# Conditioning vectors in four column groups of 32, with the bias as each vector's first product

## What was changed

A vector is made in four column groups of 32 columns, each with 256 of its 1024 values, so that a product moves 256 columns where it moved 512, and there are twice as many. The bias is loaded as four rows of 256 beside the vectors, and TensorE adds it as the first product of each vector, with one row of the identity; TensorE waits for its load there, and ScalarE no longer does. ScalarE copies all 128 rows by 256 in one instruction where it took two of 32 by 512. The widening product picks one row of a group with `row_of`, in four products of 256 columns where there were two of 512. Both memsets of `vec` are gone, and so are the waits for them.

```diff
@@ bias_rows (POOL)
-                load(vec[32:P:64, i % 2, :], a["b_ada"][l, v * D:(v + 1) * D].rearrange("(s f) -> s f", s=2), ld_bias[i % 2])
-
-            pool.wait_ge(vec_clear, 1)
+                load(vec[0:P:32, 2 + i % 2, :], a["b_ada"][l, v * D:(v + 1) * D].rearrange("(s f) -> s f", s=4), ld_bias[i % 2])
+
@@ before the bias of vector 7 (POOL)
                     pool.wait_ge(w_used, BASE["ffn0"] + 3 * N_GROUPS)
-                    pool.memset(vec[:, :, :], 0.0).then_inc(vec_clear, 1)
-                    pool.wait_ge(vec_clear, 2)
                     next_bias(7)
@@ vec_row (ACT)
                 act.wait_ge(w_used, vec_used(i))
-                act.wait_ge(ld_bias[i % 2], 16 * (i // 2 + 1))
-                for s in range(2):
-                    last = act.activation(vec[64 * s:64 * s + 32, i % 2, :], ps[64 * s:64 * s + 32, VEC_BANK[i], :], ACT.Copy)
-                last.then_inc(vec_rows, 1)
+                if i >= 2:
+                    act.wait_ge(vec_wide, i - 1)
+                act.activation(vec[:, i % 2, :], ps[:, VEC_BANK[i], 0:D // 4], ACT.Copy).then_inc(vec_rows, 1)
@@ vector (PE)
-                out_ = ps[:, VEC_BANK[i], :]
+                out_ = ps[:, VEC_BANK[i], 0:D // 4]
+                if first == 0:
+                    pe.wait_ge(ld_bias[i % 2], 16 * (i // 2 + 1))
+                    for j in range(4):
+                        row = slice(32 * j, 32 * j + 1)
+                        pe.matmul(out_[32 * j:32 * j + 32, :], ident[row, row].to_broadcast([1, 32]),
+                                  vec[row, 2 + i % 2, :], start=True, stop=False, tile_position=(32 * j, 32 * j))
...
-                        for s in range(2):
-                            done = pe.matmul(out_[HD * s:HD * s + HD, :],
-                                             condT[:, 2 * q + c:2 * q + c + 1].to_broadcast([P, HD]), w[:, c, s, :],
-                                             start=q == 0 and c == 0, stop=q == KC // 2 - 1 and c == 1)
+                        for j in range(4):
+                            done = pe.matmul(out_[32 * j:32 * j + 32, :],
+                                             condT[:, 2 * q + c:2 * q + c + 1].to_broadcast([P, 32]), w[:, c, j, :],
+                                             start=False, stop=q == KC // 2 - 1 and c == 1, tile_position=(0, 32 * j))
@@ over_rows (PE)
-                for s in range(2):
-                    rows_ = slice(HD * s, HD * s + HD)
-                    last = pe.matmul(ps[:, WIDE_BANK[i] + s, :], two_rows[rows_, :].to_broadcast([HD, P]),
-                                     vec[rows_, i % 2, :], start=True, stop=True)
+                for k in range(2):
+                    for s in range(2):
+                        rows_ = slice(HD * s, HD * s + HD)
+                        last = pe.matmul(ps[:, WIDE_BANK[i] + s, k * 256:(k + 1) * 256],
+                                         row_of[rows_, k:k + 1].to_broadcast([HD, P]), vec[rows_, i % 2, :],
+                                         start=True, stop=True)
```

More of the change, by code:

```diff
@@ L227, in build @@
         vec_made = semaphore("vec_made")
-        vec_clear = semaphore("vec_clear")
         ld_bias = [semaphore(f"ld_bias{i}") for i in range(2)]
@@ L363, in build @@
         xT_lo = sb("xT_lo", [P, KC, T], F32R)
-        with nc.sbuf_tensor("vec", [P, 2, FG], F32) as vec:
+        with nc.sbuf_tensor("vec", [P, 4, D // 4], F32) as vec:
             pass
@@ L449, in build @@
         condT = sm(8)
-        two_rows = sm(1)
+        row_of = sm(2)
         ar = Cut(arena)
@@ L1106, in conditioned @@
                 if l == 0:
-                    act.wait_ge(vec_clear, 1)
                     vec_row(0)
@@ L1336, in vector @@
                     n[0] += 1
-                    w = raw[:, k % RAW, :].rearrange("p (c s f) -> p c s f", c=2, s=2)
+                    w = raw[:, k % RAW, :].rearrange("p (c j f) -> p c j f", c=2, j=4)
                     for c in range(2):
-                        for s in range(2):
-                            done = pe.matmul(out_[HD * s:HD * s + HD, :],
-                                             condT[:, 2 * q + c:2 * q + c + 1].to_broadcast([P, HD]), w[:, c, s, :],
-                                             start=q == 0 and c == 0, stop=q == KC // 2 - 1 and c == 1)
+                        for j in range(4):
+                            done = pe.matmul(out_[32 * j:32 * j + 32, :],
+                                             condT[:, 2 * q + c:2 * q + c + 1].to_broadcast([P, 32]), w[:, c, j, :],
+                                             start=False, stop=q == KC // 2 - 1 and c == 1, tile_position=(0, 32 * j))
                     done.then_inc(w_used, 1)
@@ L2349, in _ @@
             step(dve.memset(tick, 0.0))
-            dve.memset(vec[:, :, :], 0.0).then_inc(vec_clear, 1)
             dve.wait_ge(ld_ident, 16)
-            step(dve.tensor_reduce(two_rows, ident[:, 0:P:32], AX.X, ALU.add))
+            first_rows = ident.rearrange("p (s k m) -> p k s m", s=2, k=2)[:, :, :, 0]
+            step(dve.tensor_reduce(row_of, first_rows, AX.X, ALU.add))
             dve.wait_ge(cond_tr, got(cond_tr))
```

## The computation

```python
cond = jax.nn.silu(c)                                   # 1 x 1024
for l in range(2):
    mod = cond @ w_ada[l] + b_ada[l]                    # 1 x 6144, float32
    sh1, sc1, g1, sh2, sc2, g2 = jnp.split(mod, 6, axis=-1)
    h = rms_norm(x, g_norm_mix[l]) * (1 + sc1) + sh1
    ...                                                 # h @ w_in, three mixers, @ w_out
    x = x + g1 * mix
    h = rms_norm(x, g_norm_ffn[l]) * (1 + sc2) + sh2
    ...                                                 # dense layer (l = 0) or experts (l = 1)
    x = x + g2 * y
```

## Baseline

| what | value |
|---|---|
| time, median of 3 (lowest to highest) | 2428.16 us (2427.64 to 2430.68) |
| profiled execution, span | 2431.8 us |
| PE, DVE, ACT busy | 95%, 76%, 55% of the span |
| PE products of the vectors, L1340 | 384, union 91.8 us, median 592 ns each |
| granted clock 117 to 131 us, third vector before attention, layer 0 | 1.00 |
| granted clock 199 to 204 us, one slot of vector 5 | 0.56 |
| granted clock 434 to 443 us, vector 7 | 1.00 |
| granted clock 443 to 452 us, behind vector 7 | 0.65 |

### Profiler output for the unedited kernel

The page is one execution under the profiler, slowest core; times in us unless marked ns, Lnnn a source line. Parts: engine busy times, 40 slices in busy tenths (PEclk is TensorE's granted clock), DMA queues, the critical chain, the costliest instruction groups (busy, mean ns, idle before and its releaser), DMA issues.

```text
span 2431.8 us, 30442 instructions
## 1 busy us (share of the span) xinstructions
PE 2303.9 (95%) x12485; PEld 1891.5 (78%) x12485; DVE 1842.6 (76%) x2245; ACT 1327.9 (55%) x1345; POOL 34.1 (1%) x62
## 2 busy tenths in 40 slices
PE   7989999997999999999999999997979999888999
PEld 4766999656678888888888888885768997656998
DVE  4756564675789888888888888995747887775887
ACT  4333543443467777777777777774454434475432
POOL 1000000000100000000000000000000000000000
PEclk9988999997999999999999999998989999879999
DMA  9635655672589999999999999994505554402553
GB/s 342 228 133 169 222 185 181 206 251 77 168 312 373 361 347 358 366 364 345 364 373 358 338 364 370 365 352 139 167 28 175 189 190 135 149 1 91 181 189 104
DMA packets 281283, 584.43 MB, mean 240 GB/s; under 512 B 12030, under 2 KB 86892, under 8 KB 281008
## 3 DMA queue, kind: packets, MB, share of 16 engines
q1 hardware_dynamic: 277600, 572.33, 66.9%
q0 software_dynamic: 3536, 10.08, 1.3%
HBM read 581.32 MB, written 1.05 MB: 239 GB/s over the span
## 4 chain that ended last, share of the span: by engine, by line
PE 85%; DVE 8%; ACT 3%; DMA 2%; issue 1%; POOL 0%; DVEq 0%; ACTq 0%; POOLq 0%
PE ps L1287 24%; PE ps L1288 24%; PE ps L1289 24%; PE ps L1340 2%; DVE w_lo L1915 2%; DMA raw<-in_w_ada 1%; PE ps L1675 1%; PE ps L1419 1%; PE ps L1404 1%; PE ps L1442 1%; PE ps L1531 1%; PE ps L1692 1%; ACT arena L1001 1%; DVE arena L1932 1%; PE ps L1576 1%
## 5 line engine op out<-in xcount | busy, mean ns | idle before, releaser
L904 ACT ACTIVATE w_hi<-raw 128x2048 fp32r<-128x2048 f32 x500 | 948.5, 1906 | 429.7 <-PE ps L1289 322.5
L1915 DVE TENSOR_TENSOR w_lo<-raw,w_hi 128x2048 fp32r<-128x2048 f32 x500 | 1117.3, 2271 | 35.4 <-ACT w_hi L904 32.4
L1287 PE MATMUL ps<-w_hi,xT_hi 128*128 128x512 f32 (+4 forms) x1184 | 464.4, 392 | 14.8 <-DVE w_lo L1915 5.1
L1288 PE MATMUL ps<-w_lo,xT_hi 128*128 128x512 f32 (+4 forms) x1184 | 458.6, 387 | 0.0
L1289 PE MATMUL ps<-w_hi,xT_lo 128*128 128x512 f32 (+4 forms) x1184 | 458.3, 387 | 0.0
L1287 PE MATMUL ps<-xT_hi,w_hi 128*128 128x256 f32 x1056 | 299.7, 284 | 4.4 <-DVE xT_lo L1966 4.4
L1289 PE MATMUL ps<-xT_hi,w_lo 128*128 128x256 f32 x1056 | 299.6, 284 | 0.0
L1288 PE MATMUL ps<-xT_lo,w_hi 128*128 128x256 f32 x1056 | 299.5, 284 | 0.0
L1287 PE MATMUL ps<-w_hi,aT_hi 128*128 128x512 f32 (+1 forms) x744 | 287.6, 386 | 2.0 <-DVE aT_lo L2277 1.4
L1288 PE MATMUL ps<-w_lo,aT_hi 128*128 128x512 f32 (+1 forms) x744 | 287.3, 386 | 0.0
L1289 PE MATMUL ps<-w_hi,aT_lo 128*128 128x512 f32 (+1 forms) x744 | 286.8, 386 | 0.0
(11 more groups left out here) (368 smaller groups left out, 2368.3 us busy)
## 6 DMA issues: line engine op xcount, KB each, us to landing
raw<-in_moe_w_gate SPq DMA_DIRECT2D x112, 1024.0 KB, 5.7
raw<-in_moe_w_up SPq DMA_DIRECT2D x112, 1024.0 KB, 5.4
raw<-in_moe_w_down SPq DMA_DIRECT2D x112, 1024.0 KB, 5.5
raw<-in_w_ada SPq DMA_DIRECT2D x48, 1024.0 KB, 5.9
raw<-in_f_w_up SPq DMA_DIRECT2D x44, 1024.0 KB, 5.1
raw<-in_f_w_down SPq DMA_DIRECT2D x22, 1024.0 KB, 5.1
raw<-in_w_in SPq DMA_DIRECT2D x20, 1024.0 KB, 7.3
raw<-in_a_w_in SPq DMA_DIRECT2D x12, 1024.0 KB, 5.3
```

What stands on the lines that cost most here:

```text
L904: act.activation(w_hi[:, k % HI, 0:size], raw[:, r, 0:size], ACT.Copy).then_inc(ring.w_hi_ready, 1)
L1287: pe.matmul(out_, lh, rh, start=start, stop=False)
L1288: pe.matmul(out_, lh, rl, start=False, stop=False)
L1915: dve.tensor_tensor(w_lo[:, k % RAW, 0:size], raw[:, k % RAW, 0:size], w_hi[:, k % HI, 0:size].bitcast(F32), ALU.subtract).then_inc(ring.w ...
```

## Expected

TensorE was taken to bound most of the span, with a chain of waits through TensorE, w_ada arrivals, ScalarE's copy and widening in four vector stages; gains less a 3.0 us loss summed to -2.3 us: 2426 us, between 2418 and 2434.

## Measured

Change in run time: +0.50%.

The change made the kernel slower. Over ten runs of each, its median is 2441.26 us (2435.01 to 2449.05) against 2430.15 us (2426.47 to 2436.08) for the kernel before: a ratio of 1.0050, with a 95% interval from 1.0039 to 1.0060. The profiled execution spans 2436.5 us, 4.7 us more than that of before; its mean granted clock is 0.948, where it was 0.956.

A forecast was written before the change was run, and what follows sets the result against it.

The forecast's parts named there:

- Narrower products: Vector stages: with four column groups overlapping, a slot takes about 0.9 us instead of 1.77, and one copy about 0.4 us.
- The wait for vector 7: Behind the dense layer: products wait for the bias until near 440.0 us, partly at low clock; costs about 3 us.
- The third vector before each attention: Attention stages: its bias wait mostly fits in the wait for the slots; each stage gains 0.5 us.
- The start: The stage at the kernel's start, where conditioning vectors are made: a gain of 1.7 us.
- strongest case for a slower kernel: Late biases idle TensorE 5 us in three stages, clock falls low; about 2436 us; chance of over 0.2% slower 0.22.
- from the widening ahead of layer 0's output projection to the end of its dense layer: Single slot before the output projection gains 0.3 us; first dense layer's weights, asked for earlier, gain 1.2 us.
- the last vector: Last conditioning vector, whose consumer also waits for VectorE: a gain of 0.8 us.

## Looking back

### Why the prediction was wrong

The forecast was a small gain, 2426 us within 2418 to 2434; the kernel came to 2441.26 us against 2430.15, 0.50% slower. The main cause is the place of the bias: as each vector's first product it makes TensorE, which works in order, wait for a 4 KB load that is asked for only moments before. With the bias products and their wait put behind the weight slots, and every other part of the change kept, the kernel took 0.9981 of the time before; with that wait alone added to the old kernel it took 1.0077.

- **Narrower products.** The forecast was 0.9 us a slot instead of 1.77. Held: with the wait out of the way, the four slots of vector 7 took 3.66 us, 0.92 each, at the full clock. The Trainium skill, in "TensorEngine Tiling (Array Packing)", section "Theoretical Speedup", gives a tiling factor of 2 for a small dimension of up to 64 and of 4 for one of up to 32; the traces agree, as two groups took 1.77 us a slot and four groups with half the columns each took 0.92. The copy fell from 1.19 to 0.38 us, as forecast.

- **The wait for vector 7, which the forecast calls the first vector of layer 1.** The forecast named it, with the bias issued at the end of the dense layer, landing about 5.3 us later, and a cost of about 3 us. The mechanism was right and the size was not: the stage from the dense layer's last product to the widened vector went from 9.5 to 14.4 us, a loss of 4.9. The load took 4.9 us, nearly as forecast. What was mis-sized is what follows the idle time: the forecast let the clock be low for part of the slots, but they took 6.52 us, 1.63 each, nearly all at the low level (0.55 granted). The bias products themselves, 1.0 us ahead of the slots, had no term in the forecast either. With products of the identity run during the wait, the same slots took 3.66 us and the stage 11.5, so about 2.9 of the 4.9 us are clock and not delay. Putting this one wait behind its slots brought the whole kernel from 1.0050 to 1.0015 of the time before.

- **The third vector before each attention.** The forecast had the wait "mostly" fit into the time in which slots arrive, for a gain of 0.5 us in either layer. This step failed in layer 1, which lost 2.8 us; layer 0 gained 0.8 in this trace and lost 0.7 in another of the same code up to there. Even by the forecast's own rows the wait doesn't fit: asked for at 121.63 us and 5.3 us on its way, the bias lets four slots of 0.9 us end near 130.5, where the last slot's arrival at 128.44 would let them end at 129.3 (an estimate). The forecast also took the old arrivals as given. But the old kernel's first eight slots there were paced by its products, 14.31 us with no wait for a load, and a slot's next load waits for its use. With the bias behind the slots, the last slot's products of layer 0 began 20.4 us after the stage did (127.96 less 107.55), where they had begun after 22.5 (128.44 less 105.97). So the weights were ready sooner than thought, and TensorE stood in front of loaded slots for 5 us, with a clock of 0.73 behind it in layer 0 and 0.65 in layer 1. With every bias behind its slots these stages take 22.6 and 23.1 us, against 25.8 and 26.1 in the old kernel. With the third vectors' biases alone put there they take 24.0 and 26.3, with no wait for a bias but with more products at the low clock.

- **The start.** A gain of 1.7 us was forecast; the second vector's widening ended 1.2 us later than before, at 33.9 instead of 32.6 us. The granted clock from 12 to 31 us was 0.80, which had been 1.00, and the widening took 2.1 us instead of 1.13; the last slot also arrived about 1 us later. With the bias behind the slots the clock there was 0.73, so it is not the bias that lowers it. TensorE was busy for less of this stretch, 14.5 us and 12.5 with the bias behind the slots, where it had been 15.8. That this lowers the clock is not shown: in a run with the same start as the change, TensorE was busy for 14.4 us at a clock of 0.95. The last slot came late in all five kernels with four groups (29.3 to 29.6 us for its first product, against 28.3), and no run shows why.

- **The clock.** The forecast's strongest case for a slower kernel was idle TensorE, a clock at its low level, and 2436 us. That is what happened, and it costs more than that. The Trainium skill, "TensorE: Matmul & The Clock Gate", section "Loop structure matters more than you think", describes products that run cold behind a wait for DMA; the trace agrees, with slots of 1.63 us behind an idle 5.25 us and of 0.92 us where that time was filled.

What stays open: the three stages and the start add up to 8.1 us, and small gains take off a little over 1, while the two traces differ by 4.7 us and the medians by 11.1. The gains were 0.7 us from the widening ahead of layer 0's output projection to the end of its dense layer, where 1.5 were forecast, and 0.7 at the last vector, where 0.8 were. The traces do not settle the rest, because each is one execution, and stretches that the change doesn't touch differ between them too: the attention of layer 0, from its first product to the widening behind it, took 62.3 us in the old kernel's trace, 59.1 in the changed one's and 61.9 in that with the bias behind the slots.

### What to carry to other kernels

An operand that arrives late belongs at the end of an accumulation: a sum does not care about its order, and an engine that works in order does. When a wait moves from one engine to another, ask for each instance what that engine could have done meanwhile, and when the load was asked for, since the same wait cost TensorE no idle time at eight vectors here, 2.9 us at one and some 5 us at three. When an operand is read earlier than before, ask also whether it could be loaded earlier: the third vector's bias row is free once the first vector's bias products have read it, at 107.6 us before layer 0's attention, but its load still waits for that vector's widening and is issued at 120.71. No run here tried that. Price an idle TensorE with its low clock behind it: here that was 2.9 us on top of the delay at one stall.

### What the runs showed of the hardware that was not expected

In the changed kernel a 4 KB load of a bias, asked for alone, took 2.0 us where the transfer engines were idle otherwise (busy share 0.00), and 4.7 to 5.2 us beside the weight stream (0.66 to 1.03). The Trainium skill, "DMA: Bandwidth & Descriptors", section "Anatomy of one DMA — SWDGE (gpsimd) path", puts the fixed cost of such a load at about 2.0 us; the quiet loads agree, and those beside the weights took about two and a half times that.

A bias product has one row and moves 256 columns, yet the eight records of one bias took 0.63 us at the full clock and 1.08 at the low one, some 60% of a whole weight slot's 1.07 us at the full clock. Over twelve vectors that is 10.7 us of TensorE for a sum that the old kernel had within its widening product, which took 1.13 us at the full clock in both kernels.
